# Issuing the expert-V gathers 18 places instead of 16 behind the expert-U gathers

### Which function is being tuned?

```python
def peer_ffn(n, w_query, sub_keys, expert_u, expert_v):
    ...
    def block(xt):                      # 128 tokens
        q = (xt @ w_query).reshape(T, Hh, 2, PEER_HALF)
        s = jnp.einsum('thpc,pnc->thpn', q, sub_keys)
        ...                             # two top-16, then the top 16 of the 256 pairs: eidx (T, 8, 16)
        g = jax.nn.softmax(fv, axis=-1)
        ue = expert_u[eidx]             # rows of 1024 f32
        ve = expert_v[eidx]
        act = jax.nn.gelu(jnp.einsum('td,thkd->thk', xt, ue), approximate=False)
        return jnp.einsum('thk,thkd->td', g * act, ve)
```

### What was edited?

U gather s keeps its place. V gather s - 18 now stands behind it, where V gather s - 16 stood. The wait for the head's turned indices moves with the head's first V gather, and two more places are run at the end for the last V gathers. No buffer, no ring and no other engine's order is changed.

```diff
+V_BEHIND = 18
...
-            for s in range(0, HEADS * TOPK + TOPK):
-                G, k = s // TOPK, s % TOPK
-                if k == 0:
-                    if G < HEADS:
+            for s in range(0, HEADS * TOPK + V_BEHIND):
+                if s < HEADS * TOPK:
+                    G, k = s // TOPK, s % TOPK
+                    if k == 0:
                         pool.wait_ge(idx_ready, G + 1)
-                    if G > 0 and G - 1 not in BY_TOKEN:
-                        pool.wait_ge(idx_v_ready, turned(G - 1) + 1)
-                if G < HEADS:
                     gather_u(G, k)
-                if G > 0:
-                    gather_v(G - 1, k)
+                if s >= V_BEHIND:
+                    G, k = (s - V_BEHIND) // TOPK, (s - V_BEHIND) % TOPK
+                    if k == 0 and G not in BY_TOKEN:
+                        pool.wait_ge(idx_v_ready, turned(G) + 1)
+                    gather_v(G, k)
```

### What does the profiler show before the change?

One profiled execution on the slowest core, in us unless ns is written; L12 is line 12 of the kernel. 1 busy time (PEld: TensorE's weight loads), 2 busy tenths in 40 slices (PEclk: granted clock), 3 DMA queues, 4 the chain that ended last, 5 costly groups with the idle time before them and its releaser, 6 DMA issues.

```text
span 3291.0 us, 36246 instructions
## 1 busy us (share of the span) xinstructions
PE 2650.5 (81%) x12372; PEld 1686.5 (51%) x12372; DVE 2167.1 (66%) x5255; ACT 782.6 (24%) x1748; POOL 1625.3 (49%) x1567
## 2 busy tenths in 40 slices
PE   7989998655666757766776767667799999899998
PEld 6878744323333334444344444345466666566665
DVE  5552555457868768777697787677277755566556
ACT  2221222112213223223133133388011101000001
POOL 0000356666646565555464555677355564455543
PEclk9989999877878878788888878777899999999999
DMA  6103689898989998988897988999999999999997
GB/s 245 46 21 138 222 305 344 322 376 335 350 331 346 335 358 327 345 330 302 324 358 307 354 328 304 369 383 396 361 379 378 376 400 402 376 403 402 401 401 298
DMA packets 339759, 1075.93 MB, mean 327 GB/s; under 512 B 33972, under 2 KB 74104, under 8 KB 338552
## 3 DMA queue, kind: packets, MB, share of 16 engines
q0 software_dynamic: 221184, 805.40, 64.5%
q1 hardware_dynamic: 118392, 268.21, 21.8%
HBM read 1031.13 MB, written 42.35 MB: 326 GB/s over the span
## 4 chain that ended last, share of the span: by engine, by line
PE 58%; issue 11%; DVE 9%; DMA 8%; ACT 5%; another core or an unknown queue 4%; POOL 3%; SPq 1%; DVEq 0%; ACTq 0%; POOLq 0%
PE bank L2171 21%; PE xs_ahead L2171 17%; PE xs L2171 14%; PE acc L2171 6%; DMA weights<-u_blocks 3%; DVE work L1990 2%; POOL work L1239 2%; POOL work L1219 2%; DMA work<-expert_u,chosen 1%; DVE work L1631 1%; ACT work L1259 1%; DVE work L1639 1%; DMA work<-expert_v,idx_v 1%; DMA out<-y 1%
## 5 line engine op out<-in xcount | busy, mean ns | idle before, releaser
L1219 POOL DMA_INDIRECT work<-expert_u,chosen x716 | 770.8, 1077 | 854.7 <-DVE chosen L1639 344.5
L1239 POOL DMA_INDIRECT work<-expert_v,idx_v x516 | 524.6, 1017 | 562.9 <-PE acc L2171 363.3
L1990 DVE CUSTOM_DVE_ANT_0 work<-work,xs 128x1024 f32<-128x1024 f32 x420 | 507.6, 1217 | 55.3 <-PE xs_ahead L2171 17.5
L2171 PE MATMUL bank<-weights 128*128 128x256 f32 x2048 | 472.7, 385 | 41.8 <-DMA weights<-u_blocks 41.2
L2171 PE MATMUL xs_ahead<-work 64*128 64x128 f32 (+3 forms) x1746 | 428.7, 403 | 93.3 <-ACT weights L1259 35.7
L2171 PEld LDWEIGHTS bank<-weights 128*128 128x128 f32 x2048 | 394.6, 193 | 150.6 <-issue 77.0
L1990 DVE CUSTOM_DVE_ANT_0 work<-work 128x1024 f32<-128x1024 f32 x296 | 361.1, 1222 | 151.2 <-DMA work<-expert_u,chosen 135.2
L2171 PEld LDWEIGHTS xs_ahead<-work 128*128 128x128 f32 (+1 forms) x1746 | 263.4, 215 | 249.5 <-issue 205.2
L2171 PE MATMUL acc<-work,lw 128*32 128x512 f32 x2064 | 332.1, 691 | 61.9 <-DMA work<-expert_v,idx_v 48.9
L2171 PE MATMUL bank<-weights,n2T 128*128 128x256 f32 x1024 | 270.9, 424 | 104.7 <-ACT lw L1259 60.7
L1631 DVE TENSOR_TENSOR work<-work,weights 128x256 f32<-128x256 f32 x128 | 54.6, 426 | 379.5 <-ACT work L1503 303.9
(11 more groups left out here) (280 smaller groups left out, 3514.4 us busy)
## 6 DMA issues: line engine op xcount, KB each, us to landing
weights<-u_blocks SPq DMA_DIRECT2D x128, 512.0 KB
work<-expert_v SPq DMA_DIRECT2D x128, 512.0 KB
work<-kv_dram SPq DMA_DIRECT2D x72, 256.0 KB
w_dram<-weights SPq DMA_DIRECT2D x8, 2048.0 KB, 10.8
weights<-w_dram SPq DMA_DIRECT2D x32, 512.0 KB
weights<-w_in SPq DMA_DIRECT2D x6, 2048.0 KB
work<-expert_u,chosen POOLq DMA_INDIRECT x716
mix_dram<-work SPq DMA_DIRECT2D x34, 256.0 KB, 2.4
```

The lines of the kernel that those rows point to most:

```text
L1219: pool.indirect_dma_start(out=slot(s), out_offset=None, in_=expert_u, in_offset=bass.IndirectOffsetOnAxis(ap=chosen[:, G % PICKED_HEADS, k ...
L1239: pool.indirect_dma_start(out=slot(s), out_offset=None, in_=expert_v, in_offset=bass.IndirectOffsetOnAxis(ap=picks, axis=0)).then_inc(v_la ...
L1990: nc.vector.tensor_tensor_reduce(slot(s), slot(s), rows, 1.0, 0.0, ALU.mult, ALU.add, dots[:, d:d + 1]).then_inc(dotted, 1)
L2171: return nc.tensor.matmul(out_, lhsT, rhs, start=start, stop=stop, skip_group_check=True)
```

### What were the times without the change?

| what | value |
|---|---|
| median of 3 runs | 3303.2 us (3294.26 to 3311.18) |
| the profiled execution: time, span | 3292.69 us, 3291.0 us |
| PE busy | 2650.5 us (81%) |
| DVE busy | 2167.1 us (66%) |
| POOL (GpSimd) busy | 1625.3 us (49%) |
| ACT busy | 782.6 us (24%) |
| queue of the gathers | 805.40 MB, 64.5% of the 16 DMA engines' span |
| HBM read and written | 1031.13 MB and 42.35 MB, 326 GB/s over the span |
| chain that ended last | PE 58%, issue 11%, DVE 9%, DMA 8%, ACT 5%, POOL 3% |

### Did it help?

New time over old: 1.0064, so slower.

With the V gathers 18 places behind, the kernel takes 3326.7 us (median of 16 runs, 3309.4 to 3341.7) against 3306.5 us for the kernel before on the same chip (16 runs). The ratio is 1.0064, with a 95% interval from 1.0043 to 1.0086: slower by 0.64%, where 3253 us and a gain of 1.5% had been forecast.

What follows compares the result with a forecast made beforehand. Between 400 and 2060 us the prediction put VectorE's wait for U tiles on the path; the dense stage, bound by transfers, should not change. 3303 - 65 + 15 = 3253 us, range 3195 to 3318 us.

Steps and rivals of the forecast that it cites:

- GpSimd's waits for the sums will mostly vanish: Between 400 and 2060 us, most of GpSimd's 314.3 us waiting for TensorE's sums vanishes or becomes costless waits for dots.
- The DMA share of 0.87 that the forecast named for this stretch: Between 400 and 2060 us, DMA share 0.87 against 1.02 in the dense stage, so transfers have room to move earlier.
- About half of VectorE's wait for U tiles, 65 us, comes back: Between 400 and 2060 us, VectorE's 129.6 us wait for U tiles lies on the path; about half, 65 us, returns.
- the broad stretch that the forecast argued from: 400 to 2060 us, where gathers and mixers share the engines and the change was said to act.
- The slot count of the forecast: Ring of 9: V gather 4v+1 needs a sum due in slot 4v+12; moved behind U gather 4v+19, it follows dot 4v+13.
- TensorE's wait for V tiles may grow by some 15 us: A set's last V tile is asked for up to two slots later; TensorE's 53.8 us wait may grow some 15 us.
- The sum of the two terms: Whole kernel: 65 us gained on U tiles and 15 us lost on V tiles, 3303 - 65 + 15 = 3253 us.
- The way to a slower kernel that the forecast named: Sums wait for V tiles in most sets, doubling 53.8 us, U tiles no earlier: about 3355 us; chance of slower 0.17.

Runs made afterwards that it cites:

- The change at early places alone: V gathers 18 places behind U up to V place 91, 16 behind after that, against the kernel before the change: 3305.4 us, ratio 1.0034.
- at late places alone: V gathers 16 places behind U up to V place 91, 18 behind from place 92, against the kernel before the change: 3300.3 us, ratio 1.0009.

### Why was the prediction wrong?

**The main cause.** The change asks for every V tile two places later and leaves TensorE's sum of it in its slot. The V tile's lead over its sum shrinks, TensorE stands at the sum, and all that follows in its order (scores, the attention mixers) comes later. With the V gathers 18 places behind and the sums moved two slots later (the adding of the finished sums with them), the kernel took 3267.7 us, 1.0% less than before the change, where the change alone took 0.64% more; with only the adding moved it took 0.75% more. At 20 places behind, with the sums unmoved, it took 3419.9 us, 4.0% more, and TensorE's wait for V tiles between 400 and 2060 us was 223.6 us, against 82.2 at 18 and 53.8 at 16; about a third of that loss arose in another stage, where VectorE adds V tiles itself. So it is shown that the loss hangs on how many slots lie between a V gather and its sum. By which steps the stalls at the sums become lost time is not shown.

**"GpSimd's waits for the sums will mostly vanish": right.** They fell from 314.3 to 116.6 us between 400 and 2060 us, and waits for dots took their place (50.3 to 260.6 us). As forecast, this gave no time by itself. (The DMA share of 0.87 that the forecast named for this stretch is that of 1200 to 1600 us; from 400 to 2060 us it was 0.89.)

**"About half of VectorE's wait for U tiles, 65 us, comes back": the wait was mis-sized and mis-priced.** It fell by 30.6 us, from 129.6 to 99.0. Most of it was never in the broad stretch that the forecast argued from. Waits between 400 and 680 us, the kernel before:

```profile
DVE work L1990 <- DMA work<-expert_u,chosen: 90.9, 46, 13.0
...
PE acc L2171 <- DMA work<-expert_v,idx_v: 21.7, 7, 9.8
```

and the kernel after:

```profile
DVE work L1991 <- DMA work<-expert_u,chosen: 74.1, 36, 8.3
...
PE acc L2172 <- DMA work<-expert_v,idx_v: 44.8, 9, 11.2
```

Of the 129.6 us, 90.9 lay in these first 280 us, where rings are short. The slot count of the forecast was made for the ring of 9, which comes later; there U tiles already lay 8.7 us (median, by the DMA packets) in front of their dots, and a still earlier U gather freed little. Nor is a us of this wait worth a us of the kernel: with the V gathers 16 behind and the sums two slots later it grew to 203.3 us, and the kernel took 3282.5 us, 0.3% less than before the change.

**"TensorE's wait for V tiles may grow by some 15 us": the term that was too small, and the step that failed.** It grew by 28.4 us, from 53.8 to 82.2, and 23.1 us of that in the first 280 us (21.7 to 44.8 above). The forecast worked out when a V gather could be issued and not how long its tile then had until its sum. By the DMA packets a V gather lands 6 us after its issue. In the early sets the median lead over the sum was only 2.0 us before the change, which left little room for two places; it was 0.8 us after it, though this figure is rough (1.5 us in a kernel whose early places were unchanged). In the sets of the longer ring it went from 10.4 to 7.5 us, and to 1.8 us at 20 places behind.

**The sum of the two terms: not the whole loss.** With the sizes that were measured, the forecast's sum would be 3303 - 30.6 + 28.4 = 3301 us, about as before. The kernel lost some 20 us, so counting these two waits one for one lacks a term. The profiles show it as slower matmuls (below).

**The gain exists, but is covered.** With the V gathers 18 behind and the sums two slots later, V gathers and sums stand to each other as before the change, and the U gathers run two places ahead of both: 3267.7 us, 1.0% less. In its profile the gain does not show as a shorter wait of VectorE for U tiles, which was 135.1 us against 129.6 before. Among the kernels with later sums, going from 16 to 18 places took the time from 3282.5 to 3267.7 us and that wait from 203.3 to 135.1 us, while TensorE's wait for V tiles grew from 36.6 to 67.9 us. The way to a slower kernel that the forecast named, sums that wait for V tiles in most sets with U tiles no earlier, is right in its first half, though "most" holds only for the early sets (13 of 23; 12 of 102 later), and VectorE's wait for U tiles did fall.

**What stays open.** In the profiled pair the span grew by 27.0 us, TensorE's busy time by 33.8 us (2650.5 to 2684.3) for the same matmuls, and its idle time fell by 6.8 us. So the stalls at the sums took the place of other stalls, and the lost time shows as matmuls at a lower granted clock: 0.878 against 0.888. That pair overstates it, since 18 runs of the changed kernel have a mean of 0.880 and 29 runs of the kernel before, in a later session, 0.884; at 20 places behind it was 0.872. That the stalls at the sums lower the clock is likely but was not shown apart from the stalls.

Nor is it settled where the 0.64% arises. The change at early places alone cost 0.34% (0.07 to 0.62), at late places alone 0.09% (-0.12 to 0.29). In the profiled pair, however, the changed kernel was, by its dots, only 3 us late at place 92 and lost 23 us between places 200 and 300 (337.9 to 361.2 us), where the clock fell from 0.84 to 0.80 and TensorE's wait for V tiles rose from 1.5 to 13.0 us. With the change at late places alone the same places took 354.3 us, but most of that was made up again by place 400.

Why the kernels with later sums beat the kernel before is open too. TensorE's wait in front of the scores for a copy that ScalarE makes (of the weights of the sums) was 60.7 us between 400 and 2060 us before the change, 28.6 after it, and 17.1 and 10.1 with the later sums at 18 and 16 places. No run separates this from the lead of the V tiles.

### What carries over to other kernels?

When a transfer is moved back in an issue order, count the time from its issue to its consumer as well as the wait that it no longer causes; if the consumer's slot is fixed, move it along. A wait taken from an issuing engine is no gain by itself: see which compute engine, bound to its order, receives the tile later. Count slots for each stage with its own ring size: here V tiles had a median lead of 2.0 us in the stage with the shortest rings and 10.4 us in the next.

### What did the runs show of the hardware that was not expected?

The landing time of a gather hardly depended on how the orders were set: the median for the V tiles of sets 0 to 124 was between 5.9 and 6.1 us in all kernels run here, though the DMA share between 400 and 2060 us went from 0.87 (20 behind) to 0.92 (18 behind with later sums). A wait on VectorE and one on TensorE went with very different times: 73.7 us more on VectorE with a kernel 0.3% faster, when TensorE waited 17.2 us less. The kernel could also lose some 20 us while TensorE's idle time in the profile fell by 6.8 us, because its matmuls took longer.
